# Two mixture-of-experts stages: padding rows, the accumulator's place and the order of TensorE's work in a block

## The edit

Unused slots of a block now have the index T, which lies out of bounds both for the gather and for the scatter, so the scatter leaves those rows out; one index table serves both. In the second expert stage the accumulator is the output tensor itself, and the copy at its end is gone. In a block TensorE makes the first of the two rows of the down product, turns the next block's gathered rows, and then makes the second row; it waits for the gathered rows' high and low parts by halves. The powers of the state-space parameters are worked out by GpSimd and no longer by VectorE.

```diff
 class Moe:
-        self.acc = nc.dram_tensor(f"{name}_acc", (T + P, D), F32, kind="Internal").ap()
+        self.acc = nc.dram_tensor(f"{name}_acc", (T, D), F32, kind="Internal").ap() if acc is None else acc
+        self.spare = nc.dram_tensor(f"{name}_spare", (P, D), F32, kind="Internal").ap()
...
 def stage_dispatch(s, mo, gate, mask, start, idx, row_w, side=None):
-                pool.iota(empty_i[:, :], pattern=[[1, P]], base=T, channel_multiplier=0).then_inc(iotas, 1)
-                pool.iota(idx_s[:, 0:2], pattern=[[0, 2]], base=T, channel_multiplier=1).then_inc(iotas, 1)
-                pool.iota(idx_s[:, NB + 2:NB + 3], pattern=[[0, 1]], base=T, channel_multiplier=1).then_inc(iotas, 1)
+                pool.iota(empty_i[:, :], pattern=[[0, P]], base=T, channel_multiplier=0).then_inc(iotas, 1)
...
 def stage_experts(s, mo, start, idx, row_w):
                     pool.indirect_dma_start(mo.acc, bass.IndirectOffsetOnAxis(ap=is_now[q][:, 0:1], axis=0), y_blk[:, q * D:(q + 1) * D], None,
-                                            compute_op=ALU.add).then_inc(added, 16)
+                                            bounds_check=T - 1, oob_is_err=False, compute_op=ALU.add).then_inc(added, 16)
...
-                def down(g, r):
-
-                    pe.wait_ge(y_ready, g + 1)
-                    pe.wait_ge(hh_ready, g + 1)
-                    pe.wait_ge(hl_ready, g + 1)
-                    for f in range(KF):
-                        for n in range(2):
...
-                    last.then_inc(down_done, 1)
+                def down(g, r, f):
+
+                    if f == 0:
+                        pe.wait_ge(y_ready, g + 1)
+                        pe.wait_ge(hh_ready, g + 1)
+                        pe.wait_ge(hl_ready, g + 1)
+                    for n in range(2):
...
+                    if f == KF - 1:
+                        last.then_inc(down_done, 1)
...
-                    pe.wait_ge(xh_ready, 2 * (g + 1))
-                    pe.wait_ge(xl_ready, 2 * (g + 1))
                     to = bgu.rearrange("p (u f) -> p u f", u=2)
                     for k in range(KD):
+                        if k % 4 == 0:
+                            pe.wait_ge(xh_ready, 2 * g + k // 4 + 1)
+                            pe.wait_ge(xl_ready, 2 * g + k // 4 + 1)
...
                     last.then_inc(gu_done, 1)
+                    down(g, r, 0)
                     pe.wait_ge(gathered, 16 * (g + 2))
                     turn()
-                    down(g, r)
+                    for f in range(1, KF):
+                        down(g, r, f)
...
-    def powers(self, dve):
-        c = self.s.dve_c
+    def powers(self, pool):
+        c = self.s.pool_c
+        pool.wait_ge(self.inputs_ready, 1)
...
 def stage_qkv(s, qT, kT, v_tok, q_tok, k_tok, bias, ssm):
                     pool.tensor_tensor(flat(sq[g]), flat(toks[g]), flat(toks[g]), ALU.mult).then_inc(squared, 1)
+                ssm.powers(pool)
...
-                copies(2, (ssm.factors, ssm.inputs, ssm.powers))
+                copies(2, (ssm.factors, ssm.inputs))
...
 def ffn2(s, merged, yaT, mT, mT_cut, x_kept):
-    mo = Moe(s, "moe2", E2, TOP2, F2)
+    mo = Moe(s, "moe2", E2, TOP2, F2, acc=s.out[0])
...
-            sp.dma_start(s.out[0], mo.acc[0:T, :]).then_inc(out_stored, 16)
-            sp.wait_ge(out_stored, 16)
```

More of the change, by code:

```diff
@@ L1369, with __init__ @@
 class Moe:
-    def __init__(self, s, name, E, K, F):
+    def __init__(self, s, name, E, K, F, acc=None):
         self.name, self.E, self.K, self.F = name, E, K, F
@@ L1490, in finish, with stage_dispatch @@
         c.wait(dve)
-def stage_dispatch(s, mo, gate, mask, start, idx_g, idx_s, row_w, side=None):
+def stage_dispatch(s, mo, gate, mask, start, idx, row_w, side=None):
     nc = s.nc
@@ L1557, in _ @@
                 c = s.dve_c
-                dve.wait_ge(iotas, 4)
+                dve.wait_ge(iotas, 2)
                 c.then(dve.memset(empty[:, :, 0], float(T)))
@@ L1597, in _ @@
                 dve.wait_ge(turned, 1)
-                c.then(dve.memset(idx_g[:, NB:NB + 2], T))
-                c.then(dve.tensor_copy(idx_g[:, 0:NB], s.bank[2][:, 0:NB]))
-                c.then(dve.tensor_copy(idx_s[:, 2:NB + 2], s.bank[2][:, P:P + NB]))
+                c.then(dve.memset(idx[:, 0:2], T))
+                c.then(dve.memset(idx[:, NB + 2:NB + 4], T))
+                c.then(dve.tensor_copy(idx[:, 2:NB + 2], s.bank[2][:, 0:NB]))
                 c.then(dve.memset(row_w[:, 0:2], 0.0))
@@ L1603, in _, with stage_experts @@
                 c.wait(dve)
-def stage_experts(s, mo, start, idx_g, idx_s, row_w):
+def stage_experts(s, mo, start, idx, row_w):
     nc = s.nc
@@ L1668, in gather @@
                 def gather(g):
-                    pool.tensor_copy(ig_now[:, :], idx_g[:, bass.ds(g, 1)]).then_inc(ig_set, 1)
+                    pool.tensor_copy(ig_now[:, :], idx[:, bass.ds(g + 2, 1)]).then_inc(ig_set, 1)
                     pool.wait_ge(ig_set, g + 1)
@@ L1675, in scatter @@
                 def scatter(c, q, ready):
-                    pool.tensor_copy(is_now[q][:, :], idx_s[:, bass.ds(c, 1)]).then_inc(is_set, 1)
+                    pool.tensor_copy(is_now[q][:, :], idx[:, bass.ds(c, 1)]).then_inc(is_set, 1)
                     pool.wait_ge(is_set, c + 1)
@@ L1692, in _ @@
                         pool.wait_ge(added, 16)
-                    pool.dma_start(mo.acc[T + 64 * i:T + 64 * i + 64, :], y_blk[0:64, i * D:(i + 1) * D]).then_inc(added, 16)
+                    pool.dma_start(mo.spare[64 * i:64 * i + 64, :], y_blk[0:64, i * D:(i + 1) * D]).then_inc(added, 16)
                 pool.wait_ge(turned, 2)
@@ L1722, in turn @@
                             last.then_inc(turned, 1)
-                def down(g, r):
-                    pe.wait_ge(y_ready, g + 1)
-                    pe.wait_ge(hh_ready, g + 1)
-                    pe.wait_ge(hl_ready, g + 1)
-                    for f in range(KF):
-                        for n in range(2):
[L1731 to L1735, removed]
-                    last.then_inc(down_done, 1)
+                def down(g, r, f):
[4 more added lines that the diff above has]
+                    for n in range(2):
+                        w_hi = R(high_down[:, bass.ds(r * 2048 + (f * D + n * 512), 512)])
+                        w_lo = R(low[:, bass.ds(r * 6144 + (4096 + f * D + n * 512), 512)])
+                        pe.matmul(by[n][:, :], R(hid_high[:, f, :]), w_hi, start=(f == 0), stop=False)
+                        pe.matmul(by[n][:, :], R(hid_high[:, f, :]), w_lo, start=False, stop=False)
+                        last = pe.matmul(by[n][:, :], R(hid_low[:, f, :]), w_hi, start=False, stop=(f == KF - 1))
+                    if f == KF - 1:
+                        last.then_inc(down_done, 1)
                 def one(g, b):
@@ L1771, in _ @@
                 experts(pe, expert)
-                down(first_block(pe, E), (E - 1) % RAW)
+                for f in range(KF):
+                    down(first_block(pe, E), (E - 1) % RAW, f)
             @block.scalar
@@ L1963, in ffn1 @@
         start = tab("start1", [P, mo.E + 1], I32)
-        idx_g, idx_s = tab("idx_g1", [P, mo.NB + 2], I32), tab("idx_s1", [P, mo.NB + 3], I32)
+        idx = tab("idx1", [P, mo.NB + 4], I32)
         row_w = tab("row_w1", [P, mo.NB + 2], F32)
@@ L1968, in ffn1 @@
             router.shared.hold(routing)
-            stage_dispatch(s, mo, router.gate, router.mask, start, idx_g, idx_s, row_w, router.shared)
-        stage_experts(s, mo, start, idx_g, idx_s, row_w)
+            stage_dispatch(s, mo, router.gate, router.mask, start, idx, row_w, router.shared)
+        stage_experts(s, mo, start, idx, row_w)
     with ExitStack() as stack:
@@ L2094, in __init__ @@
         self.turn = quarter(0)[:, 256:256 + 2 * levels * GG].rearrange("p (r l g) -> p r l g", r=2, l=levels)
-        self.ins, self.b_in, self.c_in = (sem(s, f"s_{x}") for x in ("ins", "b_in", "c_in"))
+        self.ins, self.b_in, self.c_in, self.inputs_ready = (sem(s, f"s_{x}") for x in ("ins", "b_in", "c_in", "inputs_ready"))
         self.spread, self.lam_turned, self.act_in, self.act_out, self.c_turned = (
@@ L2245, in factors @@
         self.mul(dve, self.p(self.FI), self.p(self.T0), self.p(self.T2))
-    def powers(self, dve):
-        c = self.s.dve_c
-        c.then(dve.memset(self.PW[:, 0, 0, :], 1.0))
-        c.link(dve, dve.memset(self.PW[:, 1, 0, :], 0.0))
+    def powers(self, pool):
+        c = self.s.pool_c
+        pool.wait_ge(self.inputs_ready, 1)
+        c.then(pool.memset(self.PW[:, 0, 0, :], 1.0))
+        c.link(pool, pool.memset(self.PW[:, 1, 0, :], 0.0))
         for d in range(1, L2 + 1):
[L2252 to L2256, removed]
+            self.wide_complex_mul(pool, c, self.PW[:, 0, d, :], self.PW[:, 1, d, :], self.PW[:, 0, d - 1, :], self.PW[:, 1, d - 1, :], self.p(self.AR), self.p(self.AI), self.p(self.T0), self.p(self.T1))
```

(22 more changed lines are left out.)

## The program it belongs to

```python
    def body(acc, xs):
        rows, rw, e = xs
        xb = hpad[rows]
        y = (jax.nn.silu(xb @ we_gate[e]) * (xb @ we_up[e])) @ we_down[e]
        return acc.at[rows].add(y * rw[:, None].astype(y.dtype)), None
```

## The kernel as it stood

| What | Time or share |
|---|---|
| Time, median of 3 runs | 3445.2 us (3436.1 to 3446.16) |
| Profiled execution, its own time | 3447.37 us |
| Span of its profile | 3445.6 us |
| TensorE matmul busy | 2924.3 us (85%) |
| VectorE busy | 1665.7 us (48%) |
| ScalarE busy | 1169.5 us (34%) |
| GpSimd busy | 874.8 us (25%) |
| Indirect scatter-adds, GpSimd | 124, 260.0 us busy |

### One profiled run, no edit

One profiled execution on the slowest core, in us unless ns is written; L12 is line 12 of the kernel. 1 busy time (PEld: TensorE's weight loads), 2 busy tenths in 40 slices (PEclk: granted clock), 3 DMA queues, 4 the chain that ended last, 5 costly groups with the idle time before them and its releaser, 6 DMA issues. The chain is left out here.

```text
span 3445.6 us, 39527 instructions
## 1 busy us (share of the span) xinstructions
PE 2924.3 (85%) x12334; PEld 2029.3 (59%) x12335; DVE 1665.7 (48%) x2787; ACT 1169.5 (34%) x1602; POOL 874.8 (25%) x963
## 2 busy tenths in 40 slices
PE   5899979977776999899998993897896999874895
PEld 5455435546623777777777772444573666663774
DVE  3232048866534656666666553136545211435652
ACT  2000001124202656666666563103613111214652
POOL 0100035522153333333333332004420000104332
PEclk9998989968878999999999996998998999986998
DMA  4441000003225988899989884400011111317975
GB/s 160 149 147 52 0 0 1 1 4 138 104 77 178 299 243 253 286 304 315 299 269 334 269 219 137 155 1 1 18 23 49 37 37 37 135 62 252 324 217 111
DMA packets 159264, 490.71 MB, mean 142 GB/s; under 512 B 32348, under 2 KB 61648, under 8 KB 138344
## 3 DMA queue, kind: packets, MB, share of 16 engines
q1 hardware_dynamic: 115896, 362.32, 28.3%
q0 software_dynamic: 43264, 127.04, 16.3%
HBM read 418.51 MB, written 95.81 MB: 149 GB/s over the span
## 5 line engine op out<-in xcount | busy, mean ns | idle before, releaser
L1836 DVE TENSOR_TENSOR moe_low<-moe_raw,moe_high 128x2048 fp32r<-128x2048 f32 x160 | 359.6, 2289 | 81.2 <-ACT moe_high L1781 56.0
L1746 PE MATMUL psum<-moe_high,moe_xg_high 128*128 128x512 f32 x960 | 390.6, 407 | 7.2 <-DVE moe_xg_low L1841 3.0
L1748 PE MATMUL psum<-moe_high,moe_xg_low 128*128 128x512 f32 x960 | 381.4, 397 | 0.0
L1747 PE MATMUL psum<-moe_low,moe_xg_high 128*128 128x512 f32 x960 | 377.1, 393 | 0.0
L1682 POOL DMA_INDIRECT moe_acc<-moe_y_blk,moe_is_now x124 | 260.0, 2097 | 396.9 <-DMA moe_acc<-moe_y_blk,moe_is_now 355.8
L1781 ACT ACTIVATE moe_high<-moe_raw 128x2048 fp32r<-128x2048 f32 x160 | 297.4, 1913 | 0.1
L1720 PE MATMUL psum<-ident,moe_xg 128*128 128x128 f32 x976 | 135.2, 283 | 102.5 <-DMA moe_xg<-moe_rows,moe_ig_now 102.4
L1793 ACT ACTIVATE moe_y_blk<-psum,row_w 128x1024 f32 x124 | 138.1, 1114 | 246.3 <-DMA moe_acc<-moe_y_blk,moe_is_now 168.4
L1733 PE MATMUL psum<-moe_high_down,moe_hid_high 128*128 x488 | 206.6, 423 | 11.8 <-DVE moe_hid_low L1845 11.0
L1746 PEld LDWEIGHTS psum<-moe_high,moe_xg_high 128*128 128x128 f32 x960 | 181.2, 189 | 45.8 <-issue 5.8
L1748 PEld LDWEIGHTS psum<-moe_high,moe_xg_low 128*128 128x128 f32 x960 | 181.0, 189 | 43.8
(11 more groups left out here) (567 smaller groups left out, 5314.5 us busy)
## 6 DMA issues: line engine op xcount, KB each, us to landing
moe_raw<-in_we_gate SPq DMA_DIRECT2D x64, 1024.0 KB
moe_raw<-in_we_up SPq DMA_DIRECT2D x64, 1024.0 KB
moe_raw<-in_we_down SPq DMA_DIRECT2D x64, 1024.0 KB, 7.7
moe_raw<-in_w_e_gate SPq DMA_DIRECT2D x16, 1024.0 KB
moe_raw<-in_w_e_up SPq DMA_DIRECT2D x16, 1024.0 KB
moe_raw<-in_w_e_down SPq DMA_DIRECT2D x16, 1024.0 KB, 8.7
w_ring<-in_w_in SPq DMA_DIRECT2D x12, 1024.0 KB, 8.0
wada<-in_w_ada SPq DMA_DIRECT2D x8, 1024.0 KB, 10.6
```

The source lines that it names most:

```text
L1746: pe.matmul(to, x_hi, R(of_k(w_hi, k)), start=(k == 0), stop=False)
L1747: pe.matmul(to, x_hi, R(of_k(w_lo, k)), start=False, stop=False)
L1748: last = pe.matmul(to, x_lo, R(of_k(w_hi, k)), start=False, stop=(k == KD - 1))
L1836: dve.tensor_tensor(R(low[:, at:at + 2048]), raw[r][:, part], hi, ALU.subtract).then_inc(w_low, 1)
```

## On the chip

Change in run time: +5.1%.

The changed kernel takes 3615.91 us (3610.04 to 3618.92) against 3441.31 us for the kernel before in the same comparison: ratio 1.0508, 95% interval 1.0494 to 1.0522. It is slower, as forecast, but by 174.6 us where 80 were forecast (3525 us against 3445.2), and outside the range. The profiled execution has a span of 3610.7 us.

What follows compares the result with a forecast made beforehand. It took a loop through VectorE's weight cut to bind every expert's first block: 197 - 75 - 5 - 15 - 16 = +86 us, so slower: 3525 us, range 3440 to 3575, slower at 0.84.

Steps and rivals of the forecast that it cites:

- TensorE waits for the hidden low part: In each of 80 experts' first blocks, the next turn starts 2.46 us later, behind the down product's first row: 197 us more.
- Waits for gathered rows: TensorE's 102.4 us of waiting for gathers: about 75 us go, some 27 us stay at the two stage starts.
- Wait before the turned keys: Without the powers on VectorE, most of the 18.5 us wait before the turned keys goes, say 16 us.
- From the start of TensorE's last matmul to the end: At the kernel's end: output copy gone saves 14.8 us; last three scatters shorten by perhaps 5 us in all.
- The loop: In an expert's first block, the next turn waits behind VectorE's weight cut, which hangs on the turn before; once per expert.
- the length of that loop: From turn to turn, an expert's first block takes about 12.4 us where it took 9.9.
- A side step: Scattering fewer rows acts on TensorE's waits for gathers too, and shortens the last three scatters by perhaps 5 us in all.

## Looking back

### Why the prediction was right in its mechanism and wrong in its size

The change makes the kernel slower by 174.6 us, from 3441.3 to 3615.9 us. The main cause is the new order of TensorE's work alone: with only that order undone, and all the rest of the change left in, the kernel takes 3400.6 us. The terms, from the two profiles:

| Term | Predicted us | Measured us |
|---|---|---|
| TensorE waits for the hidden low part (11.0 to 201.6) | +197 | +190.6 |
| TensorE busy with the same matmuls (2924.3 to 3006.5) | 0 | +82.2 |
| Waits for gathered rows (102.4 to 32.6) | -75 | -69.8 |
| Wait before the turned keys, powers on GpSimd (18.5 to 4.2) | -16 | -14.3 |
| From the start of TensorE's last matmul to the end, no output copy (33.5 to 17.1) | -20 | -16.4 |
| Sum | +86 | +172.3 |

The spans of the two profiles differ by 165.1 us, so some -7 us lie elsewhere than in these terms. The forecast of 3525 us is 80 us above the 3445.2 us measured before, a little less than the predicted terms add up to.

**The loop was right.** The prediction said that the first row of the down product waits for the hidden low part, that VectorE makes this only behind three subtractions for the next expert's weights, that these wait (through ScalarE) for the turn before, and that the next turn, now put behind that row, closes a loop once for each expert. The trace shows it: TensorE waits for the hidden low part 80 times instead of 19, and in 78 of these, one for each expert that has a next one in its stage, VectorE had come from a weight subtraction. With one of the three subtractions cut from 2.28 to 0.22 us the changed kernel fell by 190.7 us, and the kernel before by only 19.5 us.

**The step that failed is the length of that loop.** The prediction took the row's duration, 1.49 us, from the old order, where TensorE hardly paused ahead of it (19 waits, 11.0 us in all), and so put the next turn 2.46 us later. It put the effect of the pause on TensorE's speed at nothing. But the loop leaves TensorE idle for about 2.5 us in each pass, and behind 61 of the 80 pauses its granted clock was below full, in 27 of them at 0.50 to 0.52, the 1.2 GHz level. The row took 2.17 us on average and up to 2.72, some 54 us more in all, and the turns behind it were slow in part, 164.5 us in all instead of 135.2. That is the missing term of 82.2 us, 1.03 us for each pause. From turn to turn a first block took 13.27 us on average, up to 14.12, where 12.4 were forecast; the shortest took 12.31. When ten matmuls without use filled the pause, the row took 1.48 us at a clock of 1.00, a first block 12.37 us on average, and the kernel with 1,200 matmuls more took 3609.7 us, no longer than without them. The Trainium skill, "TensorE: Matmul & The Clock Gate", Part 1, says that the clock has a half and a full level, set by how busy the engine has been of late; the trace agrees on the levels, since each record of its granted clock is 0.50 or 1.00, and values in between are means of a window. In the Trainium skill the same page's section "HAM oscillation — how this bites in real kernels" describes a loop, with longer waits than here, that pays this anew in each pass; here pauses of at most 2.7 us were enough, in 61 of 80 cases.

**A side step was wrong in its reason.** The prediction said that scattering fewer rows acts on the waits for gathers, beside the later turn. With the order undone and the padding rows still left out these waits were 100.0 us, against 102.4 before the change. So the 69.8 us that went came with the new order: the gather had time to land because TensorE was late. What holds the gathers back in the old order was not tried. The same step gave the last three scatters 5 us; the end shortened by 16.4 us in all, of which the copy had 14.8, and by 20.3 us with the order undone, so the traces put this term between 1.6 and 5.5 us.

**The other parts help.** The copy that is gone, the powers on GpSimd and the small rest gained 43 us together (ratio 0.9873, 0.9837 to 0.9910) without the new order; 14.3 us of it lie at the wait before the turned keys and 20.3 us at the end.

### What to carry to other kernels

Before a piece of work is moved ahead of another on one engine, follow what the moved piece waits for back to its source: if that chain starts at the work it was moved ahead of, a gap that was harmlessly filled becomes a loop, paid once for each pass. Price that loop with the idle time's effect on TensorE's clock, and not with durations from a stretch where the engine never paused. And a wait that disappears may only show that everything else has become later.

### What the runs showed of the hardware

The length of a pause alone did not tell how TensorE's clock stood behind it. In the changed kernel three pauses of 2.68 and 2.69 us were followed by six matmuls at a granted clock of 1.00, 0.75 and 0.50. In the kernel with the shortened subtraction a pause of 1.85 us was followed by 0.83. Behind the pauses of 0.40 and 0.65 us that the traces show it stayed at 1.00. After one pause of 2.69 us the clock was 0.50 for the first 2.7 us of work and full again in the stretch that began 3.7 us after the work did.

A pause of about 2.5 us thus cost about 3.5 us on average (201.6 + 82.2 us over 80 waits), and filling it with matmuls whose result nobody reads brought the second part back.
